# A decoder trunk on 8 cores: the first projection's columns taken K tile by K tile, with the work around them re-spread

**Trace summary.** The page is one execution under the profiler, slowest core; times in us unless marked ns, Lnnn a source line. Parts: engine busy times, 40 slices in busy tenths (PEclk is TensorE's granted clock), DMA queues, the critical chain, the costliest instruction groups (busy, mean ns, idle before and its releaser), DMA issues.

```text
span 1229.1 us, 16105 instructions; the slowest of 8 cores (1207.1 to 1229.1 us)
## 1 busy us (share of the span) xinstructions
PE 1150.9 (94%) x6098; PEld 924.8 (75%) x6098; DVE 724.6 (59%) x1141; ACT 556.1 (45%) x1166; POOL 267.1 (22%) x224
## 2 busy tenths in 40 slices
PE   1799999899998999989997899999999999989988
PEld 1699877898788977889675688886777666659754
DVE  5465636886468844797467712134345579966623
ACT  5234446444563446633564511133243468765522
POOL 4400045401463025610365000000002125200000
PEclk9998999999999999999986788999999999999999
DMA  8102122150313303141127621153213345471210
GB/s 241 47 19 63 35 53 72 45 157 32 81 50 92 115 22 95 35 138 33 38 66 189 217 69 52 55 186 130 85 66 125 126 155 197 160 247 52 65 72 19
DMA packets 63342, 116.67 MB, mean 95 GB/s; under 512 B 25530, under 2 KB 47490, under 8 KB 59170
## 3 DMA queue, kind: packets, MB, share of 16 engines
q1 hardware_dynamic: 63266, 115.65, 30.6%
HBM read 102.27 MB, written 13.36 MB: 94 GB/s over the span
## 4 chain that ended last, share of the span: by engine, by line
PE 52%; DVE 3%; issue 2%; ACT 1%; DMA 1%; POOL 0%; DVEq 0%; ACTq 0%; POOLq 0%
PE bank L552 12%; PE bank L553 11%; PE bank L554 11%; PE bank L841 2%; PE bank L953 2%; PE bank L799 1%; PE bank L2082 1%; PE bank L2017 1%; PE bank L2019 1%; PE bank L2018 1%; PE bank L2042 1%; PE bank L2040 1%; PE bank L938 1%; PE bank L2041 1%; PE bank L2092 1%
## 5 line engine op out<-in xcount | busy, mean ns | idle before, releaser
L2017 PE MATMUL bank<-uH,wxh 128*128 128x344 f32 x576 | 194.9, 338 | 40.9 <-DVE uL L1742 15.8
L2018 PE MATMUL bank<-uL,wxh 128*128 128x344 f32 x576 | 189.4, 329 | 0.0
L2019 PE MATMUL bank<-uH,wxl 128*128 128x344 f32 x576 | 189.2, 329 | 0.0
L2017 PEld LDWEIGHTS bank<-uH,wxh 128*128 128x128 f32 x576 | 112.7, 196 | 47.1 <-DVE uL L1742 18.8
L1496 POOL TENSOR_TENSOR mix<-mix,cbm 128x1024 f32<-128x1024 f32 (+2 forms) x36 | 64.5, 1791 | 341.2 <-ACT mix L1660 341.2
L2018 PEld LDWEIGHTS bank<-uL,wxh 128*128 128x128 f32 x576 | 113.1, 196 | 0.8 <-issue 0.7
L2019 PEld LDWEIGHTS bank<-uH,wxl 128*128 128x128 f32 x576 | 112.9, 196 | 0.0
L1824 DVE SCALAR_TENSOR_TENSOR xbc<-raw,cw,xbc 128x1035 f32<-128x1035 f32 x72 | 93.4, 1298 | 2.5
L1579 ACT COPY raw<-bank 128x344 f32<-128x344 f32 (+1 forms) x72 | 31.4, 444 | 124.4 <-PE bank L2019 124.4
L543 DVE SCALAR_TENSOR_TENSOR wl<-wr,gk,wh 128x512 fp32r<-128x512 f32 x120 | 81.1, 747 | 10.4 <-ACT wh L532 10.0
L552 PE MATMUL bank<-wh,yh 128*128 128x512 f32 (+1 forms) x192 | 81.6, 425 | 4.3 <-DVE wl L540 4.3
(11 more groups left out here) (302 smaller groups left out, 2608.4 us busy)
## 6 DMA issues: line engine op xcount, KB each, us to landing
wr<-in_wblk SPq DMA_DIRECT2D x21, 2048.0 KB, 10.0
wx<-in_win SPq DMA_DIRECT2D x24, 512.0 KB, 5.3
mix<-scratch_acum SPq DMA_DIRECT2D x20, 512.0 KB, 4.4
wz<-in_wz SPq DMA_DIRECT2D x4, 2048.0 KB, 12.1
scratch_yT<-yT SPq DMA_DIRECT2D x20, 256.0 KB, 4.3
yin<-scratch_yT SPq DMA_DIRECT2D x10, 512.0 KB, 4.4
xT<-in_xT SPq DMA_DIRECT2D x2, 1548.0 KB, 16.2
h<-in_xr SPq DMA_DIRECT2D x5, 512.0 KB, 5.4
```

The source lines that it names most:

```text
L2017: pe.matmul(to, wxh[:, n % 3, k, :], high, start=(k == 0), stop=False)
L2018: pe.matmul(to, wxh[:, n % 3, k, :], low, start=False, stop=False)
L2019: last = pe.matmul(to, wxl[:, n % 3, k, :], high, start=False, stop=(k == KT - 1))
```

**Timings so far.**

- median of 3 runs: 1232.91 us (1231.34 to 1359.7)
- profiled execution: 1231.22 us; its slowest core spans 1229.1 us
- spans of the cores: 1207.1 to 1229.1 us
- granted TensorE clock: 0.954 on die 0, 0.972 on die 1
- busy, slowest core: PE 1150.9 us (94%), DVE 724.6, ACT 556.1, POOL 267.1

**Reference program.**

```python
u = rms_norm(h, W['norm_w'][i])
proj = u @ in_w                      # z, then the columns xbc of the convolution, then dt_raw
acc = conv_b + xpad[:, 0:L] * conv_w[0]        # 4 taps over xbc
xbc = silu(acc)
dt = softplus(dt_raw + dt_bias)
acum = cumsum(dt * A, axis=chunk)              # running sums of the time steps
# chunked state-space product with decays exp(acum), gate silu(z), group norm, out projection
```

**Change tried.** The input comes in six loads instead of four (K tiles 2 and 3 alone, then the second weight tile, then two pairs). TensorE no longer computes the first five items one after another: for each K tile, as soon as its uL is there, it issues the matmuls of the first three items, and two steps behind those of items four and five, into five PSUM banks. The squares are added by VectorE, right after each uL, instead of by GpSimd. ScalarE starts with a one-column Square, and the high part of the second weight tile is made after K tile 3. The chain of the time steps is spread: the spread of the roots follows the second "d" item instead of the first, `steps` follows the second convolution tile, its second half is a function `softened` after the third, and the running sums come after the first cut of the fifth tile. The 18 matmuls of 32 columns for the sums of all units become two of 288 columns, over all 128 partitions of every unit; the `live` mask now zeroes the first unit's unused rows. Semaphores for the small constants are merged into one. The diff, cut to its core:

```diff
-        XLOADS = ((0, 1), (1, 2), (2, 5), (5, 8))
-        names = """const_landed vec_landed memset_done sq_ready sum_ready0 sums_full gain_landed wdt_landed wdth_ready wdtl_ready rb_mean rb_ready diag_ready diag_used rb_full rbp_ready rtok_ready
+        CONSTS = 9
+        XLOADS = ((0, 1), (1, 2), (2, 3), (3, 4), (4, 6), (6, 8))
...
         ITEMS = []
+        AHEAD = 5
+        AHEAD_BANKS = (0, 4, 6, 7, 1)
...
-                columns[3:3] = [("d", j) for j in range(3)]
+                columns[AHEAD:AHEAD] = [("d", j) for j in range(3)]
...
         def item_bank(it):
-            return 4 * (index[it] % 2)
+            return AHEAD_BANKS[index[it]] if index[it] < AHEAD else 4 * (index[it] % 2)
+
+        def item_room(i):
+
+            return {AHEAD: 2, AHEAD + 1: 1}.get(i, i - 1)
...
             load_columns(0)
-            for i in range(1, len(XLOADS)):
+            for i in range(1, 4):
                 load_x(i)
-            sp.dma_start(wdt[:, :, :], a["wdt"]).then_inc(q["wdt_landed"], 16)
             load_columns(1)
+            for i in range(4, len(XLOADS)):
+                load_x(i)
+            sp.dma_start(wdt[:, :, :], a["wdt"]).then_inc(q["const_landed"], 16)
...
-            for k in range(KT):
-                pool.wait_ge(q["sq_ready"], k + 1)
-                if k == 0:
-                    ins = pool.tensor_copy(sq[:, 2, :], sq[:, 0, :])
-                else:
-                    pool.wait_ge(q["sum_ready0"], k)
-                    ins = pool.tensor_tensor(sq[:, 2, :], sq[:, 2, :], sq[:, k % 2, :], ALU.add)
-                ins.then_inc(q["sum_ready0"], 1)
-            pool.wait_ge(q["rb_mean"], 1)
-            pool.tensor_tensor(rtok[:, 0:NU], ms[:, 0:NU], mhalf[:, 0:1].broadcast_to([P, NU]), ALU.pow).then_inc(q["rb_ready"], 1)
-
+            pool.wait_ge(q["sum_ready0"], KT - 1)
             for x, (dst, src, ready) in enumerate(((uPH, uH, "uH_ready"), (uPL, uL, "uL_ready"))):
                 pool.wait_ge(q[ready], KT)
                 pool.tensor_copy(dst[:, :, 0:NPACK], src[:, :, RES - 1:DENSE0:RES])
                 pool.tensor_copy(dst[:, :, NPACK:PACK], src[:, :, SEQ:TOK]).then_inc(q["uP_ready"], 1)
-            pool.wait_ge(q["vec_landed"], 48)
+            pool.wait_ge(q["rb_mean"], 1)
...
+            act.wait_ge(q["memset_done"], 1)
+            act.activation(ybuf[:, 3:4], ones[:, 0:1], ACT.Square)
             act.wait_ge(q["gain_landed"], 16)
             for k in range(KT):
                 act.wait_ge(xk_landed[next(i for i, (k0, k1) in enumerate(XLOADS) if k0 <= k < k1)], 16)
                 act.activation(uH[:, k, :], xT[:, k, :], ACT.Copy, scale=gk[:, 0, k:k + 1]).then_inc(q["uH_ready"], 1)
-                need(act, q["sum_ready0"], k - 1)
-                act.activation(sq[:, k % 2, :], xT[:, k, :], ACT.Square).then_inc(q["sq_ready"], 1)
+                need(act, q["sum_ready0"], k - 2)
+                act.activation(sq[:, k % 2 if k else 2, :], xT[:, k, :], ACT.Square).then_inc(q["sq_ready"], 1)
                 if k == 0:
                     high_x(0)
-            act.wait_ge(q["wdt_landed"], 16)
+                if k == 3:
+                    high_x(1)
...
-                    if it == ("d", 0):
+                    if it == ("d", 1):
                         spread_roots()
-                    if it == ("c", 0, 1, 1):
+                    if it == ("c", 0, 2, 2):
                         soft()
-                    if it == ("c", 0, 2, 1):
+                    if it == ("c", 0, 4, 0):
                         sums()
                     if it[0] == "c" and it[3] == 2:
                         f = it[2]
                         n = g * CF + f
                         if n + 2 < NG * CF:
                             high_x(n + 2)
-                        if f > 0:
+                        if n == 2:
+                            smooth(0)
+                        if f > 0 and n > 1:
...
                 if k == 0:
                     low_x(0)
+                else:
+                    need(dve, q["sum_ready0"], k - 1)
+                    dve.tensor_tensor(sq[:, 2, :], sq[:, 2, :], sq[:, k % 2, :], ALU.add).then_inc(q["sum_ready0"], 1)
+                if k == 3:
+                    low_x(1)
             dve.wait_ge(q["wdth_ready"], 1)
...
+            def softened():
+
                 dve.wait_ge(q["dt_ready"], 1)
                 dve.wait_ge(q["soft"], 2)
...
-                for r, c0, c1 in ((P, NH, NU * NH), (DSEQ, 0, NH)):
-                    dve.tensor_scalar(flat(nac)[0:r, c0:c1], bank[0:r, 7, c0:c1], -1.0, None, ALU.mult)
-                    chain(dve.tensor_copy(tiny[0:r, 4, c0:c1], bank[0:r, 6, c0:c1]))
-                    last = dve.tensor_tensor(tiny[0:r, 4, c0:c1], tiny[0:r, 4, c0:c1], bank[0:r, 7, c0:c1], ALU.subtract)
-                last.then_inc(q["dt_ready"], 1)
+                dve.tensor_scalar(flat(nac), bank[:, 7, 0:NU * NH], -1.0, None, ALU.mult)
+                chain(dve.tensor_copy(tiny[:, 4, :], bank[:, 6, 0:NU * NH]))
+                dve.tensor_tensor(tiny[:, 4, :], tiny[:, 4, :], bank[:, 7, 0:NU * NH], ALU.subtract).then_inc(q["dt_ready"], 1)
...
-                    if n == 0:
+                    if n == 1:
                         steps()
+                    if n == 2:
+                        softened()
                     if (n >= 2 and g == 0 or f >= 2) and n + 2 < NG * CF:
                         low_x(n + 2)
-                    if g == 0 and f == 1:
+                    if n == 3:
...
                 few = tri[:, RES - 1:P:RES]
+                all_units = dta[:, :, :].rearrange("p u h -> p (u h)")
+                pe.matmul(bank[:, 6, 0:NU * NH], ones[:, :], all_units, start=True, stop=True)
+                pe.matmul(bank[:, 7, 0:NU * NH], tri[:, :], all_units, start=True, stop=True)
                 for u in range(NU):
                     r, w = rows(u), width(u)
                     v = dta[0:r, u, :]
                     sparse = 0 < u <= SPARSE
 
-                    pe.matmul(bank[:, 6, u * NH:(u + 1) * NH], ones[0:r, :], v, start=True, stop=True)
-                    pe.matmul(bank[0:r, 7, u * NH:(u + 1) * NH], tri[0:r, 0:r], v, start=True, stop=True)
                     if u <= SPARSE:
                         pe.matmul(bank[yrows(u), 2, 0:NH], few if sparse else tri[0:r, 0:r], v, start=True, stop=True)
                     b, at = (1, LOFF[u]) if u <= SPARSE else (5, LOFF[u] - PACK) if u < NU - 1 else (3, 0)
                     last = pe.matmul(bank[0:NH, b, at:at + w], v, few if sparse else tri[0:r, 0:r], start=True, stop=True)
                 last.then_inc(q["ac_full"], 1)
 
+            def ahead():
+
+                def one(it, k):
+                    _, g, f, j = it
+                    c0, c1 = CUTS[j], CUTS[j + 1]
+                    to = bank[:, item_bank(it), 0:c1 - c0]
+                    high, low = uH[:, k, c0:c1], uL[:, k, c0:c1]
+                    pe.matmul(to, wxh[:, f, k, :], high, start=(k == 0), stop=False)
+                    pe.matmul(to, wxh[:, f, k, :], low, start=False, stop=False)
+                    last = pe.matmul(to, wxl[:, f, k, :], high, start=False, stop=(k == KT - 1))
+                    if k == KT - 1:
+                        last.then_inc(q["item_full"], 1)
+
+                for step in range(KT + 2):
+                    if step < KT:
+                        pe.wait_ge(q["uL_ready"], step + 1)
+                        if step == 0:
+                            pe.wait_ge(q["wxl_ready"], 1)
+                        for it in ITEMS[0:3]:
+                            one(it, step)
+                    if step >= 2:
+                        if step == 2:
+                            pe.wait_ge(q["wxl_ready"], 2)
+                        for it in ITEMS[3:AHEAD]:
+                            one(it, step - 2)
...
             for g in range(NG):
+                if g == 0:
+                    ahead()
+                    sum_squares()
                 for it in lead(g):
+                    if index[it] < AHEAD:
+                        continue
                     item(it)
-                    if it == ("c", 0, 0, 2):
-                        sum_squares()
-                    if it == ("d", 0):
+                    if it == ("d", 1):
                         spread_roots()
-                    if it == ("c", 0, 1, 0):
+                    if it == ("c", 0, 1, 2):
                         turn_steps()
-                    if it == ("c", 0, 2, 1):
+                    if it == ("c", 0, 4, 0):
```

More of the change, by code:

```diff
@@ L120, in shape_constants @@
     s = np.arange(SEQ).reshape(8, P).T
-    c["live"] = np.concatenate([np.ones((P, 1)), token_of(core, s) >= 0], 1)
+    c["live"] = np.concatenate([(i < DSEQ)[:, None], token_of(core, s) >= 0], 1)
     every = 4 * i + RES - 1
@@ L355, in trunk_kernel @@
         cv = placed("cv", YIN0, [P, 9, KVH * HD])
-        XLOADS = ((0, 1), (1, 2), (2, 5), (5, 8))
```

(47 more changed lines are left out.)

**Outcome.** The edit saved 1.3% of the run time.

The changed kernel takes 1214.6 us (median of 5 runs, 1210.72 to 1221.45) against 1233.67 us for the kernel before on the same chip. The ratio is 0.9871, 95% interval 0.9848 to 0.9894, so it is 16 us faster (1233.67 x 0.0129), with 13 to 19 us inside the interval. I had said 1210 us. The ratio leaves out the executions in which one die of the chip ran longer at a lower granted clock, which both kernels have now and then, so it is not the quotient of the two medians (0.9845, or 19 us).

A forecast was written before the change was run, and what follows sets the result against it. The first group was taken as bound by TensorE from the opening on, so time saved ahead should reach the end: 18 + 7 - 2 = 23 us off 1232.9 us, predicted 1210 us, range 1200 to 1221.

The forecast's parts named there:

- The opening's gain: First five items: all finished at about 38 us instead of near 56, by faster uL and TensorE filling its idle time; 18 us.
- the last uL near 32 us: Opening: with GpSimd out of the way, 2.5 us per K tile, all of uL there near 32 us instead of 39.3.
- the end of the items at 38 us: Opening: 120 matmuls, 18.6 us, issued from near 13 us, partly at half clock; all five items finished at about 38 us.
- The running sums: Sums of all units: sixteen fewer small matmuls hold TensorE 3.5 to 4 us instead of about 10; gain 6 to 8 us.
- The doubt whether the clock would drop: Running sums: clock was 0.53 between 90 and 97 us before; with fewer small matmuls, "perhaps no drop".
- The new waits: TensorE among the columns: VectorE's backlog grows and ScalarE's work stands ahead of an item's copy; 2 to 3 us charged.
- The sum of 23 us (18 + 7 - 2): Whole kernel: opening 18 us plus running sums 7 less new waits 2, off 1232.9 us.
- The way to a slower kernel: Opening gains nothing if items run at half clock and the first unit waits for VectorE's chain; about 1240 us, no separate chance.
- Two Silu tiles and a table load ahead of a copy: ScalarE: softplus plus two Silu tiles stand ahead of an item's copy; part of the 2 to 3 us of new waits.

**Why the prediction was right, and the one wait that it missed.**

The main cause of the outcome is the opening. The first five items of the projection are finished at 37.0 us instead of 56.1 (means of eight cores), 19 us earlier, and the first unit of the state-space product starts 18.8 us earlier; the mean core's span fell by 19.8 us and the measured time by 16 us (ratio 0.9871, 0.9848 to 0.9894). A second, smaller gain of the running sums is given back by a weight load that the change made late.

- **The opening's gain, said to be 18 us: right, at 19.** It has two parts. With the squares added by GpSimd alone put back, the five items ended 6.5 us later and the whole had the ratio 0.9928 to the kernel before (0.9871 with the full change): while GpSimd adds, a tile of the input's low part (uL, by VectorE) takes 3.2 to 3.4 us and a weight remainder 3.38, beside 1.28 and 1.22 without. With the five items computed one after another instead of K tile by K tile, they ended 10.8 us later. Both undone cost 19.7 us there; the new order of the loads, kept in that run, gained nothing by itself. I had the last uL near 32 us (it is there at 30.1) and the end of the items at 38 us (37.0 on average, 38.3 on the slowest core). The Trainium skill's page "SBUF — State Buffer", section "Who interferes with whom", says that a VectorE instruction with two SBUF inputs contends with a GpSimd instruction that reads SBUF, and that the second to issue is blocked. The traces agree with that rule: uL and the remainder each read two tiles, and both grow only beside GpSimd, which then finishes an addition every 3.2 us (22.45 / 7). By the rule the remainder's 3.38 us would be its own 1.22 us and 2.2 us of waiting; a trace shows only the whole.
- **The running sums, said to hold TensorE 3.5 to 4 us instead of 10, gain 6 to 8 us: right.** They take 2.9 us instead of 10.4, less than said. The doubt whether the clock would drop is answered: with 18 matmuls of 32 columns put back in place of two of 288, the granted clock fell to 0.50 on all eight cores, the sums took 9.2 us, and the first unit started 7.5 us later.
- **The new waits, charged at 2 to 3 us because the chain of the time steps is spread over the columns: right for what was named.** TensorE waits 1.8 us for a weight remainder of VectorE and, without the late load, 0.5 us for ScalarE's copy, 2.3 us in all. On one core of the eight the granted clock falls to 0.50 behind the 1.8 us and is back at 1.00 before 92 us. The waits for the diagonal tiles of the kernel before, 1.1 us on average, went, which I had not counted.
- **The sum of 23 us (18 + 7 - 2) is where it failed: a term is missing.** I followed the engines, and not the load queue. The running sums now come after the first cut of the fifth tile instead of within the third. The queue takes its work in order, and the seventh weight tile's load stands behind the store of the sums' copies, the wait for their last exponential and five other loads; with the columns five items further on when the sums start, that load, issued at 100.50 us and landing at 108.18, is late. ScalarE, in order too, waits 7.4 to 10.8 us for it, and TensorE 4.3 to 7.7 us for a bank. In the kernel before no such wait exists. With this load alone moved ahead of the sums, the wait fell to 0.5 us, the first unit started 7.4 us earlier (121.5 us, the wait and the lower clock behind it), and the kernel took 1200.19 us beside 1225.83 us of the kernel before on the same chip, ratio 0.9799 (0.9771 to 0.9826), which by the two ratios is some 9 us less than the changed kernel, not run on that chip. By what was measured, 19 + 7.5 + 1.1 - 2.3 - 7.4 gives 18 us at the first unit, where the traces have 18.8. That my own terms less 7 give the 16 us of the timed runs exactly is in part luck.
- **The way to a slower kernel, five items at half clock and VectorE's chain ahead of the first unit, did not come.** On the slowest core matmuls come 0.29 us apart from 13.25 to 15.97 us and 0.16 us behind, and the granted clock dips once more, to 0.87 and 0.70 between 20 and 28 us, behind a wait of 2.8 us for the second weight tile's remainder. VectorE makes that remainder from 20.63 us, behind an addition of 1.22 us, so its chain cost a little there (TensorE waits 1.9 to 2.9 us on the eight cores), and later the 1.8 us.

So the direction, the gains and the small waits were right, and the 1210 us was too low because one wait, worth 7.4 us at the first unit, was not seen. How the mean core's 19.8 us in the pair of profiles and the 16 us of the timed runs go together is not settled: the profiles are one execution each, and what lies behind the first unit was not changed, yet it takes 1062 to 1080 us on the eight cores of the changed kernel, with the granted clock. Such a spread hides 4 us. The spread chain was not undone by itself; its share is known only from the waits.

**What to carry to other kernels.**

When a chain is moved later in the program, follow each queue that takes its work in order through it, the load queue first: what stands behind the moved wait is moved with it. Here a load of half a megabyte a few steps behind cost as much as the widened products had gained. An addition given to GpSimd "for free" made VectorE's critical operations two and a half times as long; the engine that did both was faster, at 2.5 us for the pair. Where inputs arrive piece by piece and TensorE idles between them, several accumulators, here in five banks, turn that idle time into finished tiles.

**What was not expected of the hardware.**

- A row of 31 f32 matmuls of at most 128 columns (62 in the trace), the 18 of 32 columns among them, took the granted clock from 1.00 to 0.50, level 1.2 GHz, with TensorE recorded busy in 2.00 of every 2.00 us. The matmuls of 344 columns behind them ran at that level for 3 us more (98.06 to 101.10 us). With two products of 288 columns in place of the 18 and the other 13 kept, the clock stays at 1.00 on all eight cores. The Trainium skill's page "TensorE: Matmul & The Clock Gate", section "HAM oscillation — how this bites in real kernels", tells of the clock falling behind waits for a transfer; the dip to 0.83 behind the 4.7 us wait agrees; the one within the small matmuls comes without a wait.
- The granted clock read 1.00 in stretches in which matmuls came at half their usual pace: 0.29 us apart from 13.25 to 15.97 us in the changed kernel, 0.16 us behind. Count the matmuls beside the clock.
- Two Silu tiles and a table load ahead of a copy, which I had feared, cost TensorE 0.5 us. One 512 KB load issued behind five others took 7.7 us from issue to landing, where the page of before has a median of 5.3 us for such loads.
